# Deferred norm transposes, interleaved attention heads, and a reciprocal on ScalarE in a hybrid decoder layer

## What was changed

`norm_T` gets a `defer` argument: it then returns its transposes and the copy out of `pb` as a function. Both norm stages of a pass call this function one tile later, after the next tile's matmuls and adds, and once more behind the last tile. `xnb` gets a third buffer. The attention issues the scores and Exp of head h+1 ahead of the rest of head h. The reciprocal on VectorE becomes Ln and Exp with scale -1 on ScalarE.

```diff
-    xnb = Rot(fw, "xnb", [128, D], BF16, 2)
+    xnb = Rot(fw, "xnb", [128, D], BF16, 3)
...
-    def norm_T(src, R, gi, dst_buf, dst_ap):
+    def norm_T(src, R, gi, dst_buf, dst_ap, defer=False):
...
-        p_ = PB()
-        for kc in range(8):
-            tr(p_, p_[:, kc * 128:kc * 128 + R], xn, xn[:R, kc * 128:(kc + 1) * 128], R, kc == 7)
-        fw.op("dve", lambda e: e.tensor_tensor(dst_ap, p_[:].rearrange("p (k t) -> p k t", k=8)[:, :, :R],
-                                               gcols[:, gi, :].unsqueeze(2).to_broadcast([128, 8, R]), ALU.mult),
-              [p_, gcols], [dst_buf])
-        return s_
+        def part2():
+            p_ = PB()
+            for kc in range(8):
+                tr(p_, p_[:, kc * 128:kc * 128 + R], xn, xn[:R, kc * 128:(kc + 1) * 128], R, kc == 7)
+            fw.op("dve", lambda e: e.tensor_tensor(dst_ap, p_[:].rearrange("p (k t) -> p k t", k=8)[:, :, :R],
+                                                   gcols[:, gi, :].unsqueeze(2).to_broadcast([128, 8, R]), ALU.mult),
+                  [p_, gcols], [dst_buf])
+        if defer:
+            return part2
+        part2()
+        return None
...
+        pend = None
         for i, tt in enumerate(tiles):
...
-            norm_T(xt, R, G_XATTN, xn2T, xn2T[:, :, off(i):off(i) + R])
+            if pend is not None:
+                pend()
+            pend = norm_T(xt, R, G_XATTN, xn2T, xn2T[:, :, off(i):off(i) + R], defer=True)
+        pend()
...
-        for h in range(4):
+        def att_scores(h):
             pt = pT()
...
+            return pt
+
+        def att_rest(h, pt):
             pd = PF(); r_ = rd()
...
-            fw.op("dve", lambda e, pd=pd, r_=r_: e.reciprocal(r_[:, :], pd[:, :512]), [pd], [r_])
+            fw.op("act", lambda e: e.activation(r_[:, :], pd[:, :512], AF.Ln), [pd], [r_])
+            fw.op("act", lambda e: e.activation(r_[:, :], r_[:, :], AF.Exp, scale=-1.0), [r_], [r_])
...
+        pts = {0: att_scores(0)}
+        for h in range(4):
+            if h + 1 < 4:
+                pts[h + 1] = att_scores(h + 1)
+            att_rest(h, pts.pop(h))
...
+        pend = None
         for i, tt in enumerate(tiles):
...
-            norm_T(xt, R, G_FFN, xn3T, xn3T[:, :, off(i):off(i) + R])
+            if pend is not None:
+                pend()
+            pend = norm_T(xt, R, G_FFN, xn3T, xn3T[:, :, off(i):off(i) + R], defer=True)
+        pend()
```

More of the change, by code:

```diff
@@ L959, in _build @@
                     mm(p_, p_[:, :512], vmem, vmem[:, m2, (2 * h + dc) * 128:(2 * h + dc + 1) * 128], pt, pt[:, m2, :], m2 == 0, m2 == 1, m2 == 1)
-                fw.op("dve", lambda e, p_=p_, r_=r_, h=h, dc=dc: e.tensor_tensor(oT[:, 2 * h + dc, 0:512], p_[:, :512], r_[:, :], ALU.mult), [p_, r_], [oT])
+                fw.op("dve", lambda e, p_=p_, dc=dc: e.tensor_tensor(oT[:, 2 * h + dc, 0:512], p_[:, :512], r_[:, :], ALU.mult), [p_, r_], [oT])
+        pts = {0: att_scores(0)}
[3 more added lines that the diff above has]
+            att_rest(h, pts.pop(h))
         if ps_ == 3:
```

## The computation

```python
def layer(x, ...):
    ...  # input projection, mLSTM and retention heads give hm, hr
    x = x + jnp.concatenate([hm, hr], axis=-1).astype(x.dtype) @ w_out
    x = x + cross_attn(rmsnorm(x, g_xattn), mk_mem, mv_mem, w_cq, w_co)
    hf = rmsnorm(x, g_ffn)
    x = x + (jax.nn.silu(hf @ w_gate) * (hf @ w_up)) @ w_down

def cross_attn(x, mk, mv, w_cq, w_co):       # 4 heads of 256, 256 memory tokens
    q = (x @ w_cq).reshape(B, T, X_HEADS, X_HEAD_DIM).astype(jnp.float32)
    s = jnp.einsum('bthd,bmhd->bhtm', q, mk.astype(jnp.float32)) * (X_HEAD_DIM ** -0.5)
    p = jax.nn.softmax(s, axis=-1)
    o = jnp.einsum('bhtm,bmhd->bthd', p, mv.astype(jnp.float32)).reshape(B, T, D_MODEL)
    return o.astype(x.dtype) @ w_co
```

## Where the time went without the edit

| what | us |
|---|---|
| time, median of 2 runs (range) | 2923.22 (2914.28 to 2932.16) |
| time of the profiled execution | 2853.37 |
| its span on the slowest core | 2851.5 |
| TensorE matmuls busy / VectorE / ScalarE / GpSimd | 1609.9 / 919.1 / 473.8 / 431.6 |
| TensorE idle before the transposes of `norm_T`, until `xnb` is written, all 53 calls | 281.8 |
| reciprocals of the attention (L955), 16 of 3.351 us | 53.6 |
| landing of a `hin` load after its issue, median | 6.5 |
| ScalarE table loads ahead of the attention's Exp (L951), 3 of 1.283 us | 3.8 |

### One profiled run, no edit

How to read it: one execution, slowest core, us unless ns; L and a number is a source line. 1 busy time by engine, 2 the same in 40 slices (tenths; PEclk the granted TensorE clock), 3 DMA queues, 4 the chain that set the end, 5 groups by cost and what they waited for, 6 DMA issues and landing times.

```text
span 2851.5 us, 24378 instructions; the slowest of 8 cores (2835.0 to 2851.5 us)
## 1 busy us (share of the span) xinstructions
PE 1609.9 (56%) x6988; PEld 790.8 (28%) x6988; DVE 919.1 (32%) x1793; ACT 473.8 (17%) x1043; POOL 431.6 (15%) x615
## 2 busy tenths in 40 slices
PE   3102255555235176655467936784678467776786
PEld 1100122222112033333123312331233225554332
DVE  1222155455242133421141433233322433222216
ACT  1111132233100044420011011100211020000110
POOL 1220122222013266643000000000000000000000
PEclk9556576676655588865688978897889785555898
DMA  6792323227112300012313331243124323433222
GB/s 143 145 137 28 59 31 44 28 38 19 28 43 69 72 7 8 10 45 79 109 48 105 125 118 59 89 133 125 60 74 133 122 65 109 142 133 103 89 97 75
DMA packets 185995, 224.03 MB, mean 79 GB/s; under 512 B 46516, under 2 KB 154292, under 8 KB 183256
## 3 DMA queue, kind: packets, MB, share of 16 engines
q1 hardware_dynamic: 172040, 186.28, 21.9%
q0 software_dynamic: 13824, 36.20, 9.9%
HBM read 234.70 MB, written 47.53 MB: 99 GB/s over the span
## 4 chain that ended last, share of the span: by engine, by line
PE 38%; DVE 19%; DMA 18%; issue 9%; POOL 8%; ACT 6%; SPq 1%; DVEq 1%; ACTq 0%; POOLq 0%
PE pf L342 34%; DMA wp<-wu_bf 4%; DVE acc L570 3%; DMA xt<-x_p 2%; POOL stat L354 2%; ACT junk L367 2%; DVE rd L955 2%; DMA wgt<-w_in 2%; PE pf L793 2%; DMA Cb<-C_s 2%; DVE aj L975 1%; DMA hin<-hmrT_d 1%; PE pb L346 1%; DMA y_p<-ysb 1%; DVE xnb L370 1%
## 5 line engine op out<-in xcount | busy, mean ns | idle before, releaser
L342 PE MATMUL pf<-xn3T,wp 128*128 128x512 bf16 (+1 forms) x1760 | 341.6, 354 | 61.5 <-DMA wp<-wu_bf 56.5
L353 POOL TENSOR_SCALAR stat<-stat 128x1 f32<-128x1 f32 (+3 forms) x104 | 19.6, 188 | 1752.0 <-ACT junk L367 947.2
L342 PEld LDWEIGHTS pf<-xn3T,wp 128*128 128x128 bf16 x1760 | 151.0, 101 | 251.2 <-issue 104.7
L346 PE MATMUL pb<-identb,xnb 128*128 128x128 bf16 (+1 forms) x424 | 43.2, 263 | 281.8 <-DVE xnb L370 281.8
L1006 DVE TENSOR_TENSOR hT<-sgf,pf 128x512 bf16<-128x512 f32 x88 | 60.5, 688 | 335.3 <-PE pf L342 329.6
L342 PE MATMUL pf<-wp,hT 128*128 128x512 bf16 (+1 forms) x748 | 163.4, 379 | 5.1 <-DVE hT L1006 3.9
L793 PE MATMUL pf<-winB,xnT 128*128 128x512 bf16 (+1 forms) x544 | 138.4, 418 | 41.1 <-DMA winB<-w_in 39.5
L342 PE MATMUL pf<-wp,hin 128*128 128x512 bf16 (+1 forms) x272 | 92.2, 514 | 117.1 <-DMA hin<-hmrT_d 117.1
L1024 DVE TENSOR_TENSOR xres<-xres,pf 128x512 f32<-128x512 f32 (+1 forms) x204 | 138.4, 686 | 38.8 <-PE pf L342 29.3
L562 PE MATMUL pf<-xnT,winA 128*128 128x512 bf16 x256 | 88.7, 516 | 102.0 <-ACT pcj L565 63.4
L346 PEld LDWEIGHTS pb<-identb,xnb 128*128 128x128 bf16 (+1 forms) x424 | 33.0, 119 | 301.9 <-issue 301.9
(11 more groups left out here) (294 smaller groups left out, 2377.0 us busy)
## 6 DMA issues: line engine op xcount, KB each, us to landing
wp<-wg_bf SPq DMA_DIRECT2D x20, 1024.0 KB, 7.2
wp<-wu_bf SPq DMA_DIRECT2D x20, 1024.0 KB, 5.4
wp<-wd_bf SPq DMA_DIRECT2D x20, 1024.0 KB, 5.1
Kb<-ck_s SPq DMA_DIRECT2D x16, 1024.0 KB, 5.0
Vb<-cv_s SPq DMA_DIRECT2D x16, 1024.0 KB, 4.9
xt<-x_p SPq DMA_DIRECT2D x16, 512.0 KB, 9.4
wp<-wout_bf SPq DMA_DIRECT2D x8, 1024.0 KB, 8.1
xres<-x_p SPq DMA_DIRECT2D x16, 512.0 KB, 8.5
```

Source lines behind the costliest of these rows:

```text
L342: fw.op("pe", lambda e: e.matmul(oap, lap, rap, start=start, stop=stop), [lb, rb], [ob], inc=fin)
L346: fw.op("pe", lambda e: e.transpose(oap, iap, idn[:R, :R]), [ib, idn], [ob], inc=fin)
```

## Measured

New time over old: 0.9435, so faster.

| what | before | after |
|---|---|---|
| time, median (lowest to highest, runs), us | 2867.89 (2857.20 to 2932.16, 10) | 2721.77 (2699.65 to 2785.21, 12) |
| time of the profiled execution, us | 2853.37 | 2702.29 |
| its span on the slowest core, us | 2851.5 | 2700.3 |

The ratio of after to before is 0.9435, with a 95% interval of 0.9408 to 0.9462. It leaves out runs in which one die was granted a lower TensorE clock than the other, which the medians of the table still hold. 5.65% of 2868 us is 162 us (154 to 170 by the interval).

A forecast was written before the change was run, and what follows sets the result against it. Nothing was held saturated; TensorE stood still during norms, VectorE filled most of the attention. Norm stages 88 plus 6 and attention 36 gave 130 us; less 5 for loads, 2923 minus 125 is 2798 us, range 2750 to 2850.

The forecast's parts named there:

- The term of 11 us per norm stage, 94 with the fifth tiles: Norm stages: 11 us saved per stage, 88 over eight, and some 6 more for the last pass's fifth tile.
- 6.2 us with handovers: Norm tile after the change: VectorE's two adds, copy, 2.50 us wait for GpSimd's power and scaling, about 6.2 us.
- three tiles at some 4 us: Norm stage of four tiles: some 4 us less for each of three tiles; the last tile's norm stays exposed.
- The fifth tile of the last pass: Norm stages of the last pass: a short extra tile, forecast to save some 6 us more.
- The attention's 36 us: Attention: reciprocal moved to ScalarE and heads overlapped, 23.9 us to some 14.5, 9 us less, 36 in four passes.
- the feared costs: Ln/Exp table reloads (1.28 us, some 32 switches) and load waits in norm stages, ending near 2890; within 2%: chance 0.10.
- the small one: Norm stages: `hin` loads, landing 6.5 us after issue, come close to the new pace; 5 us taken off the gain.
- the 5 us set aside: Norm stages: 5 us taken off the 130 us gain for `hin` loads, which land 6.5 us after their issue.

## Looking back

### Why the prediction had the cause right and the size too small

The kernel got 5.65% faster (ratio 0.9435, 0.9408 to 0.9462). The main cause is the deferral of the norm's transposes: with it alone the kernel reached a ratio of 0.9587 (118 us), with the attention's part alone 0.9866 (38 us).

**The direction and the mechanism were right.** The prediction said that in a norm stage TensorE stands still because a tile's transposes, which wait for its norm, stand ahead of the next tile's matmuls, and that after the change VectorE's in-order list would pace a tile. The tile went from 10.0 to 5.69 us. That VectorE paces it is shown by a run that only moved the 1.22 us copy out of the transpose bank into VectorE's remaining wait: the tile fell to 4.65 us with TensorE's work unchanged. In the kernel after, the norm's square on ScalarE starts 1.25 us behind the adds, because it waits for a memset that stands behind the copy in VectorE's order; in that run it starts 0.2 us behind them.

**The starting point was wrong by 55 us.** The prediction subtracted from 2923 us, the median of two runs, which lie 2.0 and 2.6% above the fastest of the ten; the ten gave 2868. The profiled execution of 2853 us stood beside it and was not used. By medians the kernel took 146 us less (162 by the ratio) where 125 were forecast; 55 and those 21 make the 76 us by which 2798 missed 2722, below the range of 2750 to 2850.

**The term of 11 us per norm stage, 94 with the fifth tiles, was mis-sized: it measured 117.** Four steps of it failed.
- The pace was summed as 6.2 us with handovers between VectorE's instructions. There are none: its adds and copy run back to back (1.47 us for two adds, 1.22 for the copy), and the tile is 5.69.
- By the prediction's own figures three tiles at some 4 us are 12 us; it took 11 and gave no reason.
- The length of a stage before was read from windows of 41.4 us, the second of which ended at 1806.00; its stage ended at 1808.71, when the next stage's first matmul ran, and is 44.06 us long. The six stages of four tiles average 43.0 us before and 29.6 after, 13.4 less each.
- The fifth tile of the last pass was called short. It has 16 rows, but as many matmuls of 512 columns and the same chain of engines, and took as long as the others: that pass's two norm stages lost 17.3 and 19.5 us.

**The prediction left TensorE's clock out.** Behind each wait of 4.27 us the next matmuls ran at first at the 1.2 GHz level, 5.30 us for 16 that take 3.62 at 2.4 GHz (they start 427 ns apart at first and 216 ns at the end). With the kernel before kept as it was and the wait filled with 18 matmuls of no use, the norm stages fell by 51.5 us and the query projections by 9.9. So the clock alone is worth 44% of what the deferral gave in the norm stages (51.5 of 117 us). It can't stand in for it, since those tiles stay at 8.3 us. What it adds in the kernel after was not measured by itself. An estimate from these rows: if the matmuls still took 5.30 us there, with 0.45 us from the start of the transposes to the next matmul, TensorE would need about 5.75 us a tile, close to VectorE's 5.69. By that estimate most of the deferral's gain does not hang on the clock; no run shows it.

**The attention's 36 us were right: 39 measured.** VectorE's reciprocal and two products, 4.84 us a head, were the limit. With the reciprocal alone moved, the attention of a pass fell from 23.9 to 17.6 us; with the heads interleaved alone it stayed at 23.9 (ratio 1.0017); with both it is 14.2. Interleaving is worth another 3.4 us in that pass, but only once ScalarE, with its wait of 0.83 us a head, is the limit.

**Of the feared costs only the small one came.** Ln and Exp reloaded no tables. The Trainium skill, ScalarE: Activation LUTs, section "Table sets: the hidden batching unit", says that one set holds exp and ln, so that the pair needs one load; the trace agrees, with three loads in the attentions before and three after. The loads of the head outputs made TensorE wait inside a stage 3.19 us once in pass 1 and 1.25 in pass 3, near the 5 us set aside; the 117 us hold these waits already. The gate-and-up and down stages were 8.8 us longer than before, but the run with the copy moved, whose norm stages are shorter still, had 401.8 and 289.1 us there against 403.1 and 289.2 before, so nothing shows that the gain is given back there.

### What to carry to other kernels

When an in-order engine stands still for another engine's chain, put the next tile's independent work ahead of the part that waits; then sum the new pace over the engine that now goes round without a gap, by its rows and without an allowance for handovers, and look whether some of its work fits into the wait that it has left. Interleaving gains nothing while one engine is full: in this attention it was worth 0 us while the reciprocal stood on VectorE and 3.4 us in the pass shown once it had left. Take the starting time from many runs, or from a profiled execution that agrees with the fastest of them, and price a wait of TensorE with the slow matmuls behind it. And see what the change leaves: at the start of each of passes 2 to 4 TensorE stands still for 33 to 35 us in both kernels, until the first head outputs land, some 100 us in all and nearly as much as the deferral brought. In the row of the kernel after for pass 2 that wait stands ahead of the first norm stage; what it would take to shorten it was not tried:

```profile
1642.34 9.47 PE L342 MATMUL pf<-wp,hin 128*128 128x512 bf16 x32 [33.16 <-DMA hin<-hmrT_d]
```

### What the runs showed of the hardware

**A wait of 4.27 us of TensorE was paid twice.** Behind such waits the granted clock of two inner tiles of pass 2 was 0.83 to 0.84, and 16 matmuls took 5.24 and 5.30 us; behind waits of 0.38 to 0.39 us (the kernel before with its waits filled by useless matmuls) and of 1.64 us (the kernel after) it was 1.00 and the 16 matmuls took 3.62 us. In the kernel after a wait of 5.08 us behind the last tile is still there in the first norm stage of pass 2, and the next stage starts at the 1.2 GHz level: the query projection takes 17.66 us at 0.84, with the waits filled 14.86 at 1.00. The row of the kernel after:

```profile
1672.27:1689.93 17.66, 16.77 (x64) 6.91 (x65) 0.00 (x0) 4.78 (x8) 0.00 (x0) 0.84 0.20 60
```

At the 2.4 GHz level the 64 matmuls of 512 columns take 13.97 us, 215.8 ns from start to start. The Trainium skill, TensorE: Matmul & The Clock Gate, section "Wait — 56ns, not 53.3ns?", gives 215.7 ns from start to start for such a matmul at 2.4 GHz and 426.7 at 1.2; the trace agrees with the first.

**A reciprocal on VectorE costs as much as five products.** On a 128x512 tile it took 3.35 us, the product of the same shape 0.69 (4.8 times less), and Ln and Exp on ScalarE together 1.22.
